# A seventh weight slot laid over the residual's tile in a 32-expert decoder step, with the residual parked in DRAM

## What was changed

- The experts' weights get seven slots instead of six. The new slot lies in the tile of `x`, and its last 1,024 columns in the keys and values of the memory of the same layer.
- So `x` is stored to a DRAM tensor by chunks of 128 rows during the output projection, as each chunk's last add ends, and loaded back after the last use of the new slot (expert 27).
- The samples' 32 rows of the output projection, before a single product of four parts of 256 columns after both halves, become one product for each half of the columns, in four parts of 128. The ring half that held the first half's weights is filled with expert weights after that half; before, both ring slots were filled in the norm.
- GpSimd gathers the rows of experts 2 to 4 without waiting for the table of destinations, which only scatters use. TensorE turns the rows of expert 1 between the two halves of expert 0's gate and up product, before after them.

```diff
+        x_kept = nc.dram_tensor("residual_rows", (T, D), F32, kind="Internal").ap()
...
-        def project_out(l, halves, junk, prefetch):
+        def project_out(l, halves, junk, prefetch, prefetch_half, s_xk):
...
+            def final_add(c):
+                return NC_P + 4 + (c + 1 if c < NC_P else NC_P + 4)
...
                     prefetch(sp)
+                    sp.wait_ge(s_m, NC_P + 1)
+                    prefetch_half(sp)
+                    for c, r in enumerate(ROWS):
+                        sp.wait_ge(s_v, final_add(c))
+                        sp.dma_start(x_kept[offset(c):offset(c) + r, :], x[:r, c, :]).then_inc(s_xk, 16)
...
-                    pe.wait_ge(s_v, 1)
-                    sample_parts(pp[0], mergedT, [lambda j, q=q: halves[q // 2][0][:, j, (q % 2) * 256:(q % 2 + 1) * 256] for q in range(4)]).then_inc(s_m, 1)
+                        pe.wait_ge(s_v, 2 * k + 1)
+                        sample_parts(pp[k], mergedT, [lambda j, q=q, w=w: w[:, j, q * P:(q + 1) * P] for q in range(4)]).then_inc(s_m, 1)
...
-        DEEP = 6
+        DEEP = 7
+        IN_RING, IN_SCALED, IN_X = (4, 5), 3, 6
         STEP = 2 * DEEP
...
+        def last_use(k):
+            return (NE - 1 - k) // DEEP * DEEP + k
...
-                gate_up_at = [w[:, 0:4096] for w in slots] + [xn_flat[:, 0:4096]]
-                down_at = [[w[:, 4096:6144]] for w in slots] + [[xn_flat[:, 4096:5120], uT_rest]]
+                x_all = x[:].rearrange("p c d -> p (c d)")
+                mem_k_own, mem_v_own = (v[:, l].rearrange("p a m -> p (a m)") for v in (mem_kT, mem_v))
+                places = {IN_SCALED: (xn_flat[:, 0:4096], [xn_flat[:, 4096:5120], uT_rest]),
+                          IN_X: (x_all[:, 0:4096], [x_all[:, 4096:5120], mem_k_own, mem_v_own])}
+                for k, w in zip((0, 1, 2) + IN_RING, own + ring):
+                    places[k] = (w[:, 0:4096], [w[:, 4096:6144]])
+                gate_up_at, down_at = ([places[k][i] for k in range(DEEP)] for i in range(2))
...
                 def weights_beyond_ring(sp):
-                    for k in (0, 1, 4):
+                    for k in (0, 1, 2):
                         fetch_weights(sp, main, k, slice(k, k + 1))
 
                 def weights_in_ring(sp):
-                    for k in (2, 3):
-                        fetch_weights(sp, main, k, slice(k, k + 1))
+                    k = IN_RING[l]
+                    fetch_weights(sp, main, k, slice(k, k + 1))
+
+                def weights_in_first_half(sp):
+                    k = IN_RING[1 - l]
+                    fetch_weights(sp, main, k, slice(k, k + 1))
...
                         sp.wait_ge(s_xs, 16 * NCH)
-                        fetch_weights(sp, main, DEEP - 1, slice(DEEP - 1, DEEP))
+                        fetch_weights(sp, main, IN_SCALED, slice(IN_SCALED, IN_SCALED + 1))
+                        sp.wait_ge(s_xk, 16 * NCH)
+                        fetch_weights(sp, main, IN_X, slice(IN_X, IN_X + 1))
...
                         if prefetch:
                             prefetch(sp, main)
+                        sp.wait_ge(main.dn, DEEP + last_use(IN_X) + 1)
+                        sp.dma_start(x[:, 0:NC_P, :], x_kept[0:SEQ, :].rearrange("(c p) d -> p c d", p=P)).then_inc(s_xr, 16)
+                        sp.dma_start(x[0:NS, NC_P, :], x_kept[SEQ:T, :]).then_inc(s_xr, 16)
                         sp.wait_ge(s_d, steps["over"])
                         sp.dma_start(over_rows, over_i[:]).then_inc(s_z, 16)
                         sp.wait_ge(s_z, 16)
+                        sp.wait_ge(s_xr, 32)
...
-                        pool.wait_ge(s_t, 2)
                         for e in range(ROWS_IN, NE):
                             gather(e)
+                            if e == ROWS_IN + 2:
+                                pool.wait_ge(s_t, 2)
                             if e >= ROWS_IN + 2:
                                 scatter(e - ROWS_IN - 2)
...
                         gate_up(pe, main, 0, 0, 0, 0)
+                        turn(pe, main, 1, 1, 0)
                         gate_up(pe, main, 0, 0, 0, 1)
-                        turn(pe, main, 1, 1, 0)
```

More of the change, by code:

```diff
@@ L1655, in _ @@
                     for c, r in enumerate(ROWS):
-                        act.wait_ge(s_v, NC_P + c + 1 if c < NC_P else 2 * NC_P + 4)
+                        act.wait_ge(s_v, final_add(c))
                         if c >= 2:
@@ L1665, in _ @@
                         dve.wait_ge(s_x, 32)
[L1666 to L1674, removed]
+                    for k in range(2):
+                        for c in range(NC_P):
+                            n = k * NC_P + c
+                            dve.wait_ge(s_m, n + k + 1)
+                            V.tensor_tensor(x[:, c, k * 512:(k + 1) * 512], x[:, c, k * 512:(k + 1) * 512],
+                                            pp[n // 2][:, (n % 2) * 512:(n % 2) * 512 + 512], ALU.add).then_inc(s_v, 1)
+                        dve.wait_ge(s_m, (k + 1) * (NC_P + 1))
+                        for q in range(4):
+                            xq = x[0:NS, NC_P, k * 512 + q * P:k * 512 + (q + 1) * P]
+                            V.tensor_tensor(xq, xq, pp[k][NS * q:NS * (q + 1), 0:P], ALU.add).then_inc(s_v, 1)
         L0.close()
-        DEEP = 6
+        DEEP = 7
+        IN_RING, IN_SCALED, IN_X = (4, 5), 3, 6
         STEP = 2 * DEEP
         ROWS_IN, ROWS_OUT = 2, 3
+        def last_use(k):
+            return (NE - 1 - k) // DEEP * DEEP + k
         def experts(l, halves, prefetch=None):
@@ L1691, in mb @@
                     return sb(f"{name}{l}", shape, dt, where=ME)
-                own = [mb(f"ring{k}_", [P, 6144]) for k in range(2, DEEP - 1)]
-                slots = [own[0], own[1], ring[0], ring[1], own[2]]
+                own = [mb(f"ring{k}_", [P, 6144]) for k in range(2, 5)]
                 def in_uT(*shapes):
@@ L1740, in fetch_down, with down_columns @@
                 def fetch_down(sp, s, k, expert):
-                    n = 2 * D // len(down_at[k])
-                    for j, to in enumerate(down_at[k]):
-                        sp.dma_start(to, dw[expert, :, j * n:(j + 1) * n]).then_inc(s.wd[k], 16)
+                    at = 0
+                    for to in down_at[k]:
+                        n = to.shape[-1]
+                        sp.dma_start(to, dw[expert, :, at:at + n]).then_inc(s.wd[k], 16)
+                        at += n
+                def down_columns(k, at, n):
+                    for to in down_at[k]:
+                        if at < to.shape[-1]:
+                            return to[:, at:at + n]
+                        at -= to.shape[-1]
                 def fetch_weights(sp, s, k, expert):
@@ L1751, in weights_beyond_ring @@
                 def weights_beyond_ring(sp):
-                    for k in (0, 1, 4):
+                    for k in (0, 1, 2):
                         fetch_weights(sp, main, k, slice(k, k + 1))
                 def weights_in_ring(sp):
-                    for k in (2, 3):
-                        fetch_weights(sp, main, k, slice(k, k + 1))
-                project_out(l, halves, xn[:, 0:2, :], weights_beyond_ring)
+                    k = IN_RING[l]
[3 more added lines that the diff above has]
+                    fetch_weights(sp, main, k, slice(k, k + 1))
+                s_xk = sem(f"route{l}_residual_stored")
+                project_out(l, halves, xn[:, 0:2, :], weights_beyond_ring, weights_in_first_half, s_xk)
                 def chunk_logits(c):
@@ L1767, in chunk_logits @@
                     ins.then_inc(s_lg, 1)
-                s_lg, s_xs = sem(f"route{l}_logits"), sem(f"route{l}_rows_stored")
+                s_lg, s_xs, s_xr = (sem(f"route{l}_{m}") for m in ("logits", "rows_stored", "residual_back"))
                 norm_transposed(f"normf{l}", x, ROWS, [(G_FFN + l, uT)], kept_rows=xn, sync_extra=weights_in_ring, on_chunk=chunk_logits, sums=x_sums,
@@ L1980, in down @@
                     for j in range(2):
-                        w = at[0][:, j * D:(j + 1) * D] if len(at) == 1 else at[j]
                         for q in range(2):
-                            ins = TE.matmul(pp[2][q * SLOTS:(q + 1) * SLOTS, 0:512], hT[b][:, j, :], w[:, q * 512:(q + 1) * 512], start=(j == 0), stop=(j == 1))
+                            ins = TE.matmul(pp[2][q * SLOTS:(q + 1) * SLOTS, 0:512], hT[b][:, j, :], down_columns(k % s.deep, j * D + q * 512, 512), start=(j == 0), stop=(j == 1))
                     ins.then_inc(s.dn, 1)
@@ L2279, in layer1_weights @@
         def layer1_weights(sp, main):
-            sp.wait_ge(main.dn, main.deep + NE - 5)
+            sp.wait_ge(main.dn, main.deep + last_use(IN_RING[0]) + 1)
             load(sp, 0, "dkv", (w_dkv, pj(I["w_dkv"])))
```

## What the kernel has to compute

```python
x = x + mix                      # mix = merged @ w_out
x = x + hier_moe(rms_norm(x, g_ffn[l]), ...)

def expert(acc, xs):             # hier_moe: scanned over all 32 experts
    wg, wu, wd, cw = xs          # [1024,256], [1024,256], [256,1024], weight of each row (0 if not chosen)
    h = jax.nn.silu(t @ wg) * (t @ wu)
    return acc + (h * cw[:, None]) @ wd, None
```

## Baseline

| | before |
|---|---|
| time, median of 3 runs | 1696.23 us (1694.53 to 1696.66) |
| the profiled execution | 1691.62 us |
| its span in the trace | 1689.5 us |
| granted TensorE clock, mean of the span | 0.922 |
| TensorE busy (matmul) | 1446.2 us, 86% of the span |
| VectorE, ScalarE, GpSimd busy | 36%, 23%, 13% |
| DMA read and written | 301.46 MB and 41.84 MB, 203 GB/s over the span |

### One profiled run, no edit

One profiled execution on the slowest core, in us unless ns is written; L12 is line 12 of the kernel. 1 busy time (PEld: TensorE's weight loads), 2 busy tenths in 40 slices (PEclk: granted clock), 3 DMA queues, 4 the chain that ended last, 5 costly groups with the idle time before them and its releaser, 6 DMA issues. The chain is left out here.

```text
span 1689.5 us, 22575 instructions
## 1 busy us (share of the span) xinstructions
PE 1446.2 (86%) x8865; PEld 972.9 (58%) x8865; DVE 611.8 (36%) x1409; ACT 384.1 (23%) x995; POOL 227.7 (13%) x227
## 2 busy tenths in 40 slices
PE   6999998999897985998784899989977958998780
PEld 3688874999775454554442566556654454554440
DVE  3355532655464033232111643365542041221114
ACT  2144233344323010111011211334422110111111
POOL 0000012011140001322222100001000002222213
PEclk9999999999786997999998899899979968999995
DMA  9822700000433635999994510305445176999975
GB/s 313 242 81 81 170 6 1 1 1 2 139 96 125 277 156 200 385 385 384 397 403 186 193 39 1 125 19 191 166 151 208 65 286 257 382 392 404 401 300 180
DMA packets 106933, 328.95 MB, mean 195 GB/s; under 512 B 19189, under 2 KB 58973, under 8 KB 81951
## 3 DMA queue, kind: packets, MB, share of 16 engines
q1 hardware_dynamic: 90546, 275.43, 44.2%
q0 software_dynamic: 15040, 47.74, 8.0%
q10 hardware_dynamic: 1248, 4.46, 0.6%
HBM read 301.46 MB, written 41.84 MB: 203 GB/s over the span
## 5 line engine op out<-in xcount | busy, mean ns | idle before, releaser
L1962 PE MATMUL pp<-ring,uT 128*64 128x256 f32 x1728 | 227.9, 406 | 40.8 <-issue 31.4
L1962 PEld LDWEIGHTS pp<-ring,uT 128*64 128x64 f32 x1728 | 123.6, 140 | 137.5 <-issue 72.4
L564 PE MATMUL pp<-uT,ring 128*128 128x272 f32 x576 | 136.8, 396 | 0.9 <-PEq L359 0.9
L564 PEld LDWEIGHTS pp<-uT,ring 128*128 128x128 f32 x576 | 109.1, 192 | 22.8 <-issue 1.0
L1644 PE MATMUL pp<-ring,uT 128*128 128x512 f32 x256 | 114.1, 609 | 4.2 <-PEq L135 4.2
L2007 ACT ACTIVATE uT<-pp 128x128 f32<-128x128 f32 x64 | 17.8, 278 | 380.6 <-PE pp L1962 380.6
L2001 DVE COPY uT<-pp 128x128 f32<-128x128 f32 x64 | 18.7, 292 | 233.6 <-PE pp L1972 233.6
L1983 PE MATMUL pp<-ring,uT 128*64 128x512 f32 x432 | 101.9, 592 | 1.2 <-ACT uT L2013 1.2
L2138 POOL DMA_INDIRECT expert_rows<-uT,row_of_slot x64 | 64.8, 1013 | 242.5 <-ACT uT L2013 242.5
L1644 PEld LDWEIGHTS pp<-ring,uT 128*128 128x128 f32 x256 | 49.8, 195 | 67.4 <-issue 67.4
L2133 POOL DMA_INDIRECT consts<-normed_rows,token_of_slot x64 | 61.2, 957 | 185.9 <-PE pp L1950 124.5
(11 more groups left out here) (615 smaller groups left out, 2449.6 us busy)
## 6 DMA issues: line engine op xcount, KB each, us to landing
ring<-in_w_exp_gate SPq DMA_DIRECT2D x54, 1024.0 KB, 21.4
ring<-in_w_exp_up SPq DMA_DIRECT2D x54, 1024.0 KB, 27.5
ring<-in_w_exp_down SPq DMA_DIRECT2D x54, 1024.0 KB, 27.8
scaled_rows<-in_w_exp_gate SPq DMA_DIRECT2D x10, 1024.0 KB, 24.6
scaled_rows<-in_w_exp_up SPq DMA_DIRECT2D x10, 1024.0 KB, 29.5
ring<-in_w_in_a SPq DMA_DIRECT2D x3, 3072.0 KB, 13.3
expert_rows<-zero_rows SPq DMA_DIRECT2D x4, 2048.0 KB
scaled_rows<-in_w_exp_down SPq DMA_DIRECT2D x10, 512.0 KB, 21.8
```

The source lines that it names most:

```text
L564: TE.matmul(pp[n % 2][:, at], w[:, j, ct * P:(ct + 1) * P], uT[:, j, t], start=(j == 0), stop=(j == DJ - 1))
L1962: ins = TE.matmul(pp[0][q * SLOTS:(q + 1) * SLOTS, b * 512:b * 512 + 2 * P], xT[b][:, j, :], w[:, :, j, q, :], start=(j == 0), stop=(j == ...
```

## Expected

The end was taken as set by how early the weight stream becomes continuous and how much it still has to move. About 13 us a layer, less charges, gave net 9.5, 19 us in all: 1677 us, range 1667 to 1687.

## On the chip

The kernel now needs 1.3% less time.

| | before | after |
|---|---|---|
| time, median of 3 runs | 1696.23 us (1694.53 to 1696.66) | 1670.81 us (1669.52 to 1672.33) |
| the profiled execution | 1691.62 us | 1672.33 us |
| its span | 1689.5 us | 1670.2 us |
| granted TensorE clock, mean | 0.922 | 0.915 |
| TensorE busy | 1446.2 us | 1445.8 us |

The ratio of the times is 0.9865, with an interval from 0.9831 to 0.9899: 25.4 us less by the medians. TensorE has the same work; the 8.9 MB more are the residual, stored and loaded back (2.23 MB each way, twice).

A forecast was written before the change was run, and what follows sets the result against it.

The forecast's parts named there:

- The sum: Whole kernel: about 13 us a layer gained before charges, net 9.5 us a layer, 19 us in all.
- Idle time filled by the seventh slot: DMA engines' hole before the continuous weight stream: 3.15 MB moved there, 7.9 us less to stream later.
- Loads issued earlier by the early gathers: First experts: a 4.2 us wait removed, expert 1's turn moved ahead 1 to 1.5 us; next loads some 5.5 us earlier.
- Samples' product in two parts: Output projection: 128 shorter instructions instead of 64, priced at 2 to 3.7 us more, all on TensorE's path.
- Loading the residual back: End of expert part: 2.2 MB or 5.6 us, behind the last weights, ending before the last scatters do.
- The forecast of the other way: Extra load delays first gathers, load back costs 5.6 us a layer, stream wins only 5 us: about 1702 us; slower, chance 0.04.
- First gathers sharing the engines with the new load: First gathers of the expert part share the DMA engines with the seventh slot's load: about 1 us.

## Review

### Why the prediction was right

The prediction was 1677 us, in a range of 1667 to 1687; the measured time is 1670.8 us, so it erred by a quarter of the gain, on the careful side. The main cause of the gain, 25.4 us by the medians, is that the stream of expert weights, which fills the DMA engines (403 GB/s, share 1.02) until shortly before the end of each layer's expert part, becomes continuous earlier and has less left to move when it does. Two parts do this about equally: the early gathers alone took the kernel before from 1693.6 to 1681.3 us, the seven slots alone (with the gathers as late as before) to 1683.7 us, and both together to 1671.2 us, in runs beside each other. In the stretches from each layer's output projection to its combine, which hold all that was changed, they won 10.0, 12.9 and 20.3 to 21.9 us.

**The sum: near, with help of errors that offset each other.** The prediction added up 9.5 us a layer; these stretches won 10.1 us in each. In layer 0 the parts as measured one by one (slot 7.5, gathers 6.2, samples' product -0.25, load back -3.1) come to 10.4 us. In layer 1 they come to 8.9 us (slot 6.7, gathers 3.8, samples' product -0.25, first gathers -1.4). The parts were not measured to better than 1 us, but it is clear that the charge for the samples' product was too high by about as much as the uncharged load back cost in layer 0 and as the gathers fell short in layer 1. That the total came so near is in part luck.

**Idle time filled by the seventh slot: right.** The prediction had 3.15 MB less to stream later, 7.9 us a layer. With the slot's loads held back until expert 0's first product was done, and all else kept, the time from the first turn to the combine grew by 7.5 and 6.7 us. What pays is that the bytes are moved in a stretch in which the DMA engines had nothing to do; with that stretch left empty, the seven slots won no more than six did (9.3 against 10.0 us over the two layers). The depth is worth less than 1 us a layer by itself: the stream behind it is full with six slots already (share 1.02, 398 GB/s).

**Loads issued earlier by the early gathers: right in kind, a little too large.** The second pair of loads came 6.4 us earlier, at 666.34 instead of 672.76 us. The prediction took a wait of 4.2 us and 1 to 1.5 us for a turn moved ahead. It left out that TensorE's product after the wait ran at a granted clock of 0.57 and took 3.20 us; without the wait the same 16 instructions take 2.03 us, at 1.00. The prediction counted 5.5 us a layer to the end; alone with six slots it won 6.2 us in layer 0 and 3.8 us in layer 1, 10.0 us in all.

**Samples' product in two parts: the term that was mis-sized.** The prediction charged 2 to 3.7 us a layer for 128 instructions instead of 64. Measured: 1.95 and 1.96 us, 3.91 in all against 3.66. The instructions of half the width take half the time, about 30 ns instead of 57, so the cost is 0.25 us. From the first load of the projection to the turn of expert 0's rows, layer 0 takes 100.6 us after and 100.4 us before. Charging it took 4 to 7 us off the forecast gain over the two layers. This doesn't by itself explain why the forecast time was 6.2 us too high: in the stretches that the change touches the gain was 20 to 22 us against the 19 forecast, and the rest of the difference is scatter of the kernel before (last paragraph).

**Loading the residual back: not wholly hidden.** The prediction had it end before the last scatters do. It holds in layer 1, where it lands at 1628.7 us and the last scatter starts at 1629.9. In layer 0, where the weights of the next layer are in the same queue ahead of it, it costs 3.1 us: with the load back taken out, the combine's first gather comes 9.7 us after the last scatter, with it 12.8 us. The last piece of the load back landed 28.4 us after its issue, at 904.9 us, while the DMA engines were nearly idle:

```profile
900.00:906.00 6.00, 0.00 (x0) 0.00 (x0) 0.00 (x0) 0.00 (x0) 0.61 (x1) 0.62 0.13 50
```

This is the windows view of the changed kernel: share 0.13 and 50 GB/s in the six microseconds in which SyncE waits for it. A division of the bytes by the full rate, which gave 5.6 us, misses such a tail. A store of 0.5 KB that SyncE issued behind it landed no earlier, at 905.2 us, and SyncE waits for both; taking the load back out moves that store ahead too, and no run parts the two. The Trainium skill, in "DMA: Bandwidth & Descriptors", under "Why a DMA increments its semaphore by 16 and not by 1", says that the engines which share a transfer finish independently and that only the full count means that all has landed. The trace doesn't show single engines; it agrees in so far as the wait ran on at a total share of 0.13. The forecast of the other way, 1702 us, had the load back cost 5.6 us in each layer, and counts the 5 us of the earlier start once; counted in both layers they give 1697 us. The load back cost 3.1 us in one layer, and both the earlier start and the filled idle time paid.

**First gathers sharing the engines with the new load: right on average.** The prediction had about 1 us a layer. In layer 1 the turn of expert 0's rows waits 6.45 us for its gather, before 5.05; in layer 0 it is 4.62 and 4.60 us.

**A part that the prediction did not price: the ring slot filled during the projection.** With both ring slots filled in the norm again, all else kept, the time rose to 1681.2 us (5.6 of these 10 us lie between the two layers' stretches, in code that was not changed; see the last paragraph). The stores of the normed rows then share the engines with 3 MB more and end later, the last fills run into the first gathers, and expert 0's turn waits 8.5 and 9.6 us: 2.9 and 3.2 us more a layer from the projection to that turn. So the small price of the shared gathers holds only because this load had been moved out of their way.

**What stays open.** The stretches that the change touches explain 20 to 22 us of the 22 to 25 between the medians. The profiled executions before and after, 1691.6 and 1672.3 us, are only 19.3 us apart, so no part of the gain lies elsewhere in them; the rest of the 25.4 us is scatter between executions (the kernel before ran from 1686.1 to 1697.7 us in 17 later runs). Between the two layers' stretches, whose code is the same, three of the kernels that undo a part of the change (gathers late, seventh slot filled late, both ring slots filled in the norm) took 374 to 376 us in their profiled executions, the others 370. Their medians lie 2 to 5 us higher than what they lost in the changed stretches alone. TensorE's granted clock goes with that. This is the windows view of that whole stretch in the changed kernel,

```profile
912.39:1282.38 369.99, 324.40 (x2018) 218.92 (x2018) 175.13 (x415) 106.57 (x263) 27.10 (x27) 0.92 0.30 111
```

and in the one with the slot filled late:

```profile
912.97:1288.82 375.85, 329.39 (x2018) 220.69 (x2018) 175.22 (x415) 106.45 (x263) 27.04 (x27) 0.90 0.30 109
```

The same 2,018 matmul instructions keep TensorE busy for 329.4 us at a mean granted clock of 0.90 instead of 324.4 us at 0.92: 5.0 of the 5.9 us. All three longer kernels have 0.90 here, all the others 0.92. Why the clock is lower under the same code was not tried.

### What to carry to other kernels

Where a stream of loads sets the end of a stage, look for the idle time of the DMA engines ahead of it: here the megabytes moved there came off the end at nearly the stream's own rate (6.7 and 7.5 us of 7.9), while a deeper ring that left the idle time empty gave less than 1 us a layer. Look next at what releases the first loads of the stream; a wait on data that only a later step needs (here a table for the scatters, waited for before the gathers) holds back the whole stream. Judge each part by the stretch that it touches, since the time as a whole also holds what the clock does elsewhere. And when a load is added to an idle stretch, see which short transfers live in it, and move something else out of their way.

### What the runs showed of the hardware

Float32 products of 32 stationary columns took time in proportion to their moving columns at the two sizes that were run, 256 and 128: 64 instructions of 256 columns took 3.66 us (57 ns each), 64 of 128 columns 1.95 us (30 ns), in stretches at the full granted clock (1.00, the 2.4 GHz level).

The end of a transfer queued behind a full stream is drawn out: in layer 0 the DMA share fell below 0.9 at about 888 us, and the last piece of the load back, 128 KB issued at 876.5 us, landed at 904.9 us.

A short wait of TensorE can cost more than its own time: after 4.2 us of waiting, 16 instructions took 3.20 us at a granted clock of 0.57, and 2.03 us without the wait, at 1.00; with the wait put back alone they took 3.25 us. In 370 us of unchanged code, a mean granted clock of 0.90 instead of 0.92 went with 5.0 us more of TensorE's busy time.
